# Three RMS norms: the scaling and the turn of a row tile as one product with a diagonal matrix

## The chip, the cores and the metric

The kernel runs on one core of one Trainium2 chip. The metric is the device time of one launch in microseconds. A core has TensorE (PE, matrix products, with PEld for its weight loads), VectorE (DVE), ScalarE (ACT), GpSimd (POOL) and SyncE (SP, which issues most transfers). Each works through its own list of instructions in order; semaphores let one wait for another.

## The reference

Two transformer-like blocks follow each other on an activation of 1024 rows by 1024 columns in f32. What matters here are its first three RMS norms and what reads them:

```python
def rmsnorm(x, g):
    var = jnp.mean(x * x, axis=-1, keepdims=True)
    return x * lax.rsqrt(var + 1e-6) * g

# first block
h = rmsnorm(x, ln1_g)                    # norm 1
proj = h @ w_in                          # mixers: convolutions, a gated linear recurrence
x = x + merged @ w_o
h = rmsnorm(x, ln2_g)                    # norm 2
x = x + (silu(h @ w_ffn_gate) * (h @ w_ffn_up)) @ w_ffn_down
x = rmsnorm(x, final_g)
# second block
h = rmsnorm(x, norm1_w)                  # norm 3
p = h @ w_in_2                           # SSD mixer, mLSTM mixer, w_out, a fourth norm
...                                      # routed experts, a last norm
```

## The kernel before

**Layout.** The 1024 rows are 8 row tiles of 128 rows (partitions) by 1024 columns. A matrix product contracts over partitions, so a norm has to hand on its result turned: 8 blocks of 128 columns (partitions) by 128 rows. Each result is also split into a rounded high part and the remainder, its low part, and `mm3` (lines 419 to 423) makes one precise product of three fast ones: high by high, high by low, low by high.

**A norm.** `norm_parts` (line 144) returns the steps of a norm as functions of the row tile t, and each of the three stages calls them in the order that suits it:
- `measure` (ACT): the sum of squares of the tile (L229) and its root (L231), as soon as the tile `x_tm` is there.
- `invert` (DVE, L281): the reciprocal of that deviation, `rstd`, one number per row.
- `scale` (ACT, L260): the tile times `rstd` into `big.xn`, which has two buffers. It waits for `s_rs` and, from tile 2 on, for the turn of tile t - 2 (`s_t`); it raises `s_xn`.
- `turn` (PE, L306): 8 transposes of 128x128 into a PSUM buffer, `big.turned`, of which there are two. It waits for `s_xn` and for the gain of tile t - 2; the last one raises `s_t`.
- `gained` (DVE, L291): the turned tile times the gain, from PSUM into one of four `xg` buffers; it raises `s_xg`.
- `high` (ACT, L266) and `low` (DVE, L297): the high part of `xg` and the remainder.
- `differences` (POOL, L322 to L327): four subtractions for each pair of tiles; they feed the seven-product scheme of the next stage.

**Norm 1** (`norm_transpose`, line 330) is the start of the kernel: eight loads from `x`, then per tile ACT does `measure(t)`, `scale(t - 1)`, `high(t - 2)`, and DVE `invert(t)`, `gained(t - 2)`, `low(t - 2)`. At tiles 4 and 5 both also split the first weights. PE turns tile t; from tile 4 on it puts 12 matmuls of the next stage's first weights behind each turn.

**Norm 2** (`add_product`, line 1119) follows the product with `w_o`. PE does the 48 matmuls of tile t and then the turn of tile t - 1; DVE adds each half of the product to the rows (L1219), which lie in two buffers; ACT measures, scales, and makes the high part of the tile before. SP stores the summed rows (L1165) and, once `s_xn` says that tile t has been scaled, loads tile t + 2 into its buffer (L1169). Its own queue is in order: the store of tile t + 1 stands behind that load.

**Norm 3** (`projections`, line 1727) begins with all rows in SBUF. PE turns tiles 0, 1 and 2, and then, for each t, does the product of tile t (24 matmuls, L421 to L423) and the turn of tile t + 3. The products' PSUM banks number four, and ACT frees the first (`row_out(0)`, L2093) only after `high(6)`. The next stage's weights are loaded when `low(7)` and all `differences` are done.

Each stage is a block of its own: its engines start when those of the block before are done. The functions that the diff touches, and what calls them:

Of the kernel before, what the change touches and what calls it, by code (L numbers as in the profile page):

```python
# [16 lines left out]
ACT = mybir.ActivationFunctionType  # L17
ALU = mybir.AluOpType
AX = mybir.AxisListType.X
P = 128  # L20
# [114 lines left out]
def norm_buffers(c, tag, kt, big):  # L135

    big.at = c.nc.sbuf_base
    big.xn = c.sb(f"{tag}_xn", [P, 2, kt * P])
    big.xg = c.sb(f"{tag}_xg", [P, 2, kt, P])
    big.turned = [c.ps(f"{tag}_turned{b}", [P, kt, P]) for b in range(2)]  # L140
    return big


def norm_parts(nc, c, tag, x_tm, gain_row, out_hl, x_dram=None, x_out=None, row_gain=None, rows_out=None, x_ready=None,
# [6 lines left out]
    tiles, d, held = tiles or x_tm.shape[1], x_tm.shape[2], x_tm.shape[1]  # L151
    kt = d // P
    ident = c.sb(f"{tag}_ident", [P, P])
# [7 lines left out]
    big = late or norm_buffers(c, tag, kt, Names())  # L161
# [14 lines left out]
    s_xn = c.sem(f"{tag}_scaled")  # L176
    s_t = c.sem(f"{tag}_transposed")
    s_xg = c.sem(f"{tag}_gained")
    s_hi = c.sem(f"{tag}_high")
    s_lo = c.sem(f"{tag}_low")  # L180
# [72 lines left out]
    def scale(act, t):  # L253

        act.wait_ge(s_rs, t + 1)
        if t >= 2:
            act.wait_ge(s_t, t - 1)
            if rows_out is not None:
                act.wait_ge(s_hr, t - 1)
        nc.scalar.activation(big.xn[:, t % 2, :], x_tm[:, t % held, :], ACT.Copy,  # L260
                             scale=rstd[:, tiles + t:tiles + t + 1]).then_inc(s_xn, 1)

    def high(act, t):
# [35 lines left out]
    def turn(pe, t):  # L299
        if t == 0:  # L300
            pe.wait_ge(s_id, 3)
        pe.wait_ge(s_xn, t + 1)
        if t >= 2:
            pe.wait_ge(s_xg, t - 1)
        for k in range(kt):
            last = nc.tensor.transpose(big.turned[t % 2][:, k, :], big.xn[:, t % 2, k * P:(k + 1) * P], ident[:])  # L306
        last.then_inc(s_t, 1)

    c.s_low, c.s_gained, c.s_scaled = s_lo, s_xg, s_xn
    if x_out is not None and rows_out is None:  # L310
        c.s_stored, c.s_finished = s_st, s_lo
    return loads, stores, pool_part, (measure_first, measure), scale, high, (norm_x, invert), gained, low, turn


# [15 lines left out]
def norm_transpose(nc, A, tag, x_tm, gain_row, x_dram, first):  # L330
# [8 lines left out]
    with ExitStack() as ctx:  # L339
        c = Core(nc, ctx)  # L340
        first.norm.turned = [c.ps(f"{tag}_turned{b}", [P, KT, P]) for b in range(2)]
        xg = first.norm.xg
        loads, _, on_pool, (_, measure), scale, high, (_, invert), gained, low, turn = norm_parts(
            nc, c, tag, x_tm, gain_row, None, x_dram, late=first.norm, square=first.norm.square, put=first.put,
            gained_free=lambda eng, t: eng.wait_ge(first.s_diff, 4 * (t // 2 + 1)))
# [773 lines left out]
def add_product(nc, tag, at, hl, pre, x_dram, norm, first, x_out):  # L1119
# [10 lines left out]
    with ExitStack() as ctx:  # L1130
        c = Core(nc, ctx)
        stage = pre.stage
        x_tm = c.sb(f"{tag}_x_rows", [P, NX, D])
# [4 lines left out]
        s_hi, s_lo, s_mm, s_add = c.sem(f"{tag}_w_high"), c.sem(f"{tag}_w_low"), c.sem(f"{tag}_products"), c.sem(f"{tag}_added")  # L1138
        big = Names()
# [3 lines left out]
        big.turned = [c.ps(f"{norm_tag}_turned{b}", [P, K, P]) for b in range(2)]  # L1143
        spot = lambda t: slice((t % 2 * T // 2 + t // 2) * P, (t % 2 * T // 2 + t // 2 + 1) * P)
        (loads, _, on_pool, (_, measure), scale, high, (_, invert), gained, low, turn) = norm_parts(
            nc, c, norm_tag, x_tm, gain_row, hl, tiles=T, x_ready=lambda eng, t: eng.wait_ge(s_add, 2 * t + 2), late=big,
            square=square, put=lambda a, t: (hl[:, a, :, spot(t)], lambda ap: ap),
            gained_free=lambda eng, t: eng.wait_ge(first.s_diff, 4 * (t // 2 + 1)))
        s_xn, first.s_gained, first.xg = c.s_scaled, c.s_gained, big.xg
        assert nc.sbuf_base <= first.raw_at  # L1150
        block = ctx.enter_context(nc.Block(no_gpsimd_drain=True))

# [3020 lines left out]
```

## Time and profile before

| what | us |
|---|---|
| median of 3 runs | 3349.15 (3346.33 to 3351.18) |
| profiled execution, its own time | 3362.79 |
| its span, from first to last instruction | 3361.0 |
| PE busy in the span | 3089.1 (92%) |
| DVE busy | 2116.1 (63%) |
| ACT busy | 1592.4 (47%) |
| POOL busy | 691.1 (21%) |
| mean granted TensorE clock | 0.96 of full speed |

The three norms end at about 52, 934 and 1688 us of the span. A record of a matmul lasts from its start to the modelled end of its result, so records overlap, and what one holds of TensorE is read from start to start. The granted clock is either 0.50 (1.2 GHz) or 1.00 (2.4 GHz); a number between them is a mean over a stretch that holds both.

### The profile page before, as it was taken

The page shows a single profiled execution, that of the slowest core. Times are in us where ns is not written, and L with a number is a line of the kernel's source. Part 1 is how long each engine was busy: PE and PEld are TensorE (multiplying, and loading weights), DVE is VectorE, ACT ScalarE, POOL GpSimd, SP SyncE. Part 2 cuts the span into 40 slices and gives each one's busy share as a digit, 9 for nine tenths or more (in the row PEclk, how much of TensorE's full clock was granted, in tenths as well). Part 3 has the DMA queues.
Part 4 walks back from the last instruction along what each step waited for, and adds up shares of the span by engine and source line. Part 5 has one row for each costly group of instructions (what it writes and reads, how often), then busy time and mean ns, then how long its engine had stood idle before and what let it go on. Part 6 is the DMA issues. An engine that isn't in the chain of part 4 may idle for free. (4 is left out here: it accounts for less than half of the span.)

```text
span 3361.0 us, 38475 instructions
## 1 busy us (share of the span) xinstructions
PE 3089.1 (92%) x13910; PEld 2504.5 (75%) x13910; DVE 2116.1 (63%) x2539; ACT 1592.4 (47%) x2275; POOL 691.1 (21%) x553
## 2 busy tenths in 40 slices
PE   6999999899999999999899999979868769999994
PEld 4777777687878888788778886767667658888883
DVE  6668677624354444433477775358566488999996
ACT  6544444412343333333444443334354258888883
POOL 4222222100232222000322221144132111111100
PEclk9999999999999999999899999989989879999997
DMA  3222232433222222634154333342153169999996
GB/s 92 68 83 77 83 108 70 160 122 111 90 75 94 76 75 82 235 115 145 72 121 123 101 107 109 110 185 112 54 181 120 47 242 374 383 378 374 381 374 232
DMA packets 374222, 516.06 MB, mean 154 GB/s; under 512 B 66832, under 2 KB 267536, under 8 KB 373040
## 3 DMA queue, kind: packets, MB, share of 16 engines
q1 hardware_dynamic: 355392, 463.49, 40.4%
q0 software_dynamic: 18672, 50.49, 4.1%
q8 instruction: 96, 1.57, 0.2%
q14 instruction: 62, 0.51, 0.0%
HBM read 441.41 MB, written 89.26 MB: 158 GB/s over the span
## 5 line engine op out<-in xcount | busy, mean ns | idle before, releaser
L3701 DVE TENSOR_TENSOR h_hl<-ex_stage,h_hl 128x1024 fp32r<-128x1024 f32 x256 | 306.9, 1221 | 48.5 <-ACT h_hl L3697 46.7
L3697 ACT ACTIVATE h_hl<-ex_stage 128x1024 fp32r<-128x1024 f32 x256 | 271.1, 1060 | 112.0 <-DMA ex_stage<-in_exp_w_up_dram 64.5
L421 PE MATMUL m_ps<-m_t,m_ring 128*128 128x512 f32 x432 | 173.5, 402 | 10.9 <-DVE m_sga L834 4.5
L422 PE MATMUL m_ps<-m_t,m_ring 128*128 128x512 f32 x432 | 169.6, 393 | 0.0
L423 PE MATMUL m_ps<-m_t,m_ring 128*128 128x512 f32 x432 | 169.5, 392 | 0.0
L3701 DVE TENSOR_TENSOR ex_w_hl<-ex_stage,ex_w_hl 128x1024 fp32r<-128x1024 f32 x128 | 152.6, 1223 | 5.0 <-ACT ex_w_hl L3697 4.8
L679 ACT ACTIVATE m_ring<-m_sums 128x512 fp32r<-128x512 f32 x108 | 67.6, 627 | 167.3 <-POOL m_sums L655 110.3
L3697 ACT ACTIVATE ex_w_hl<-ex_stage 128x1024 fp32r<-128x1024 f32 x128 | 133.1, 1055 | 25.3 <-DMA ex_stage<-in_exp_w_gate_dram 16.6
L421 PE MATMUL ff_ps<-ff_down_hl,ff_act_hl 128*128 128x512 f32 x352 | 138.8, 394 | 4.9 <-DVE ff_down_hl L1571 4.0
L422 PE MATMUL ff_ps<-ff_down_hl,ff_act_hl 128*128 128x512 f32 x352 | 137.9, 392 | 0.0
L423 PE MATMUL ff_ps<-ff_down_hl,ff_act_hl 128*128 128x512 f32 x352 | 137.9, 392 | 0.0
L421 PE MATMUL ff_ps<-ff_t_high,ff_ring 128*128 128x512 f32 x336 | 133.1, 396 | 0.9 <-DVE ff_up_odd L1556 0.9
L422 PE MATMUL ff_ps<-ff_t_low,ff_ring 128*128 128x512 f32 x336 | 133.0, 396 | 0.0
L423 PE MATMUL ff_ps<-ff_t_high,ff_ring 128*128 128x512 f32 x336 | 132.9, 396 | 0.0
L1537 DVE TENSOR_TENSOR ff_ring<-ff_stage,ff_ring 128x512 fp32r<-128x512 f32 x63 | 59.7, 948 | 109.5 <-ACT ff_ring L1459 108.7
L800 DVE TENSOR_TENSOR m_ring<-m_stage,m_ring 128x512 fp32r<-128x512 f32 x81 | 57.5, 710 | 99.0 <-ACT m_ring L679 98.7
L800 DVE TENSOR_TENSOR m_ring<-m_sums,m_ring 128x512 fp32r<-128x512 f32 x108 | 92.0, 852 | 41.4 <-ACT m_ring L679 39.5
L421 PE MATMUL ff_ps<-h_hl,ff_ring 128*128 128x512 f32 x284 | 112.2, 395 | 6.3 <-PEq L1130 6.3
L3753 POOL DMA_INDIRECT scratch_ys<-ex_ys,pair_rows x32 | 32.3, 1008 | 391.7 <-ACT ex_ys L3845 391.7
L422 PE MATMUL ff_ps<-h_hl,ff_ring 128*128 128x512 f32 x284 | 112.2, 395 | 0.0
L421 PE MATMUL m_ps<-h_hl,m_ring 128*128 128x512 f32 x248 | 103.7, 418 | 8.6 <-PEq L339 3.9
L423 PE MATMUL ff_ps<-h_hl,ff_ring 128*128 128x512 f32 x284 | 111.3, 392 | 0.0
(626 smaller groups left out, 9264.3 us busy)
## 6 DMA issues: line engine op xcount, KB each, us to landing
ex_stage<-in_exp_w_gate_dram SPq DMA_DIRECT2D x128, 512.0 KB, 5.4
ex_stage<-in_exp_w_up_dram SPq DMA_DIRECT2D x128, 512.0 KB, 6.2
ex_stage<-in_exp_w_down_dram SPq DMA_DIRECT2D x128, 512.0 KB, 6.3
m_stage<-in_w_in_dram SPq DMA_DIRECT2D x56, 512.0 KB, 5.2
ff_down_raw<-in_w_ffn_down_dram SPq DMA_DIRECT2D x44, 512.0 KB, 3.6
pc_stage<-in_w_in_dram SPq DMA_DIRECT2D x36, 512.0 KB, 5.1
ff_stage<-in_w_ffn_gate_dram SPq DMA_DIRECT2D x22, 512.0 KB, 3.8
ff_stage<-in_w_ffn_up_dram SPq DMA_DIRECT2D x22, 512.0 KB, 4.9
```

Of the source, the lines that this page charges most:

```text
L421: nc.tensor.matmul(out, w_hl[0], x_hl[0], start=first, stop=False, skip_group_check=further)
L422: nc.tensor.matmul(out, w_hl[0], x_hl[1], start=False, stop=False, skip_group_check=further)
L423: return nc.tensor.matmul(out, w_hl[1], x_hl[0], start=False, stop=last, skip_group_check=further)
L679: nc.scalar.activation(ring[:, slot(n), 0], block_of[p](q), ACT.Copy).then_inc(s_hi, 1)
L800: v.tensor_tensor(ring[:, slot(n), 1], block_of[p](q), f32(ring[:, slot(n), 0]), ALU.subtract).then_inc(s_lo, 1)
L1537: v.tensor_tensor(ring[:, slot(n), 1], block_of[p](q), f32(ring[:, slot(n), 0]), ALU.subtract).then_inc(s_lo, 1)
L3697: nc.scalar.activation(w_hl[u][:, 0], stage[:, s], ACT.Copy).then_inc(s_hi, 1)
L3701: nc.vector.tensor_tensor(w_hl[u][:, 1], stage[:, slot(e, u)], f32(w_hl[u][:, 0]), ALU.subtract).then_inc(s_lo, 1)
L3753: pool.indirect_dma_start(out=scr.ys, out_offset=bass.IndirectOffsetOnAxis(ap=scr.row[:, e:e + 1], axis=0), in_=ys[:, e % 2], in_offset=No ...
```

## The change

`scale` no longer scales the row tile. It scales the identity matrix, 128x128, by `rstd` per row: the first 128 columns of `big.xn` then hold a diagonal matrix of the reciprocal deviations. `turn` no longer transposes: each of its 8 instructions is a matrix product with the block of 128 columns of the row tile itself as the stationary operand and that diagonal matrix as the moving one, which gives the block turned and scaled. Both operands are f32. As TensorE now reads the row tile, the second norm's reload waits for the turn (`s_t`) and not for the scaling (`s_xn`).

```diff
@@ scale @@
-        nc.scalar.activation(big.xn[:, t % 2, :], x_tm[:, t % held, :], ACT.Copy,
+        nc.scalar.activation(big.xn[:, t % 2, 0:P], ident[:], ACT.Copy,
                              scale=rstd[:, tiles + t:tiles + t + 1]).then_inc(s_xn, 1)
@@ turn @@
         for k in range(kt):
-            last = nc.tensor.transpose(big.turned[t % 2][:, k, :], big.xn[:, t % 2, k * P:(k + 1) * P], ident[:])
+            last = nc.tensor.matmul(big.turned[t % 2][:, k, :], x_tm[:, t % held, k * P:(k + 1) * P], big.xn[:, t % 2, 0:P],
+                                    start=True, stop=True)
         last.then_inc(s_t, 1)
-    c.s_low, c.s_gained, c.s_scaled = s_lo, s_xg, s_xn
+    c.s_low, c.s_gained, c.s_turned = s_lo, s_xg, s_t
@@ add_product @@
-        s_xn, first.s_gained, first.xg = c.s_scaled, c.s_gained, big.xg
+        s_xn, first.s_gained, first.xg = c.s_turned, c.s_gained, big.xg
```

## Rows read from the trace of the kernel before

**Rows 1.** The page, part 1: busy us, share, instructions.

```profile
PE 3089.1 (92%) x13910; PEld 2504.5 (75%) x13910; DVE 2116.1 (63%) x2539; ACT 1592.4 (47%) x2275; POOL 691.1 (21%) x553
```

**Rows 2.** Windows in norm 2: stretch, length, busy of PE PEld DVE ACT POOL, clock, DMA.

```profile
860.00:870.00 10.00, 10.00 (x50) 8.37 (x49) 3.31 (x4) 3.63 (x5) 2.64 (x2) 1.00 0.27 93
```

**Rows 3.** Timeline of norm 1, one round: start, length, engine, line, operation.

```profile
21.45 1.13 ACT L260 ACTIVATE n_xn<-x_rows,n_rstd 128x1024 f32<-128x1024 f32 x1
21.66 1.21 DVE L291 TENSOR_TENSOR n_xg<-n_turned,n_gain 128x1024 f32<-128x1024 f32 x1
...
22.90 1.06 ACT L266 ACTIVATE h_hl<-n_xg 128x1024 fp32r<-128x1024 f32 x1 [0.31 <-DVE n_xg L291]
```

**Rows 4.** Timeline of norm 1: first turn, first products, turns 5 and 7, end.

```profile
12.12 1.94 PE L306 MATMUL n_turned<-n_ident,n_xn 128*128 128x128 f32 x8 [12.12 <-ACT n_xn L260]
...
31.15 0.80 PE L421 MATMUL m_ps<-h_hl,m_ring 128*128 128x512 f32 x1 [1.81 <-DVE h_hl L297]
...
35.41 1.04 PE L306 MATMUL n_turned<-n_ident,n_xn 128*128 128x128 f32 x8
...
42.78 1.04 PE L306 MATMUL n_turned<-n_ident,n_xn 128*128 128x128 f32 x8
...
44.26 1.21 DVE L291 TENSOR_TENSOR n_xg<-n_turned,n_gain 128x1024 f32<-128x1024 f32 x1
...
51.67 1.91 ACT L670 ACTIVATE m_t<-m_t_raw 128x2048 fp32r<-128x2048 f32 x1 [5.10 <-POOL m_t_raw L327]
```

**Rows 5.** Timeline of norm 3: first product, turn 6, its gain, fifth product, turn 7.

```profile
1628.90 0.78 PE L421 MATMUL pj_ps<-pj_w_hl,h_hl 128*128 128x512 f32 x1
...
1654.76 1.04 PE L306 MATMUL n_turned<-n_ident,n_xn 128*128 128x128 f32 x8
...
1656.79 1.21 DVE L291 TENSOR_TENSOR n_xg<-n_turned,n_gain 128x1024 f32<-128x1024 f32 x1
...
1659.62 0.79 PE L421 MATMUL pj_ps<-pj_w_hl,h_hl 128*128 128x512 f32 x1 [3.83 <-ACT pj_out L2093]
...
1668.06 1.03 PE L306 MATMUL n_turned<-n_ident,n_xn 128*128 128x128 f32 x8
```

**Rows 6.** Groups by line and form: count, busy us, mean ns, idle before.

```profile
L2661 ACT ACTIVATE sd_l<-sd_l,sd_neg_cum 128x128 f32<-128x128 f32 x112 | 34.3, 389 | 0.1
...
L3312 PE MATMUL ml_ps_t<-ml_queries,ml_keys 128*128 128x128 f32 x128 | 15.8, 277 | 1.6 <-DVE ml_yt L3235 1.6
```

**Rows 7.** Timeline of PE in the mLSTM stage, eight f32 products.

```profile
2422.89 2.00 PE L3312 MATMUL ml_ps_t<-ml_queries,ml_keys 128*128 128x128 f32 x16
```

**Rows 8.** Timeline of PE in norm 2, around the turn of tile 1.

```profile
863.33 0.39 PE L423 MATMUL wo_ps<-wo_w_hl,h_hl 128*128 128x512 f32 x1
863.56 1.03 PE L306 MATMUL n_turned<-n_ident,n_xn 128*128 128x128 f32 x8
...
864.89 0.40 PE L423 MATMUL wo_ps<-wo_w_hl,h_hl 128*128 128x512 f32 x1
```

**Rows 9.** Timelines of SP and DVE in norm 2: reload, addition of tile 2.

```profile
847.10 0.34 SPq L1169 DMA_DIRECT2D wo_x_rows<-in_x_dram  x1
...
858.38 0.69 DVE L1219 TENSOR_TENSOR wo_x_rows<-wo_x_rows,wo_ps 128x512 f32<-128x512 f32 x1 [0.56 <-PE wo_ps L423]
```

**Rows 10.** Transfers of norm 2: KB each, median us from issue to landing.

```profile
wo_x_rows<-in_x_dram SPq DMA_DIRECT2D x8, 512.0 KB, 3.2
```

**Rows 11.** Windows around clock changes, columns as in rows 2.

```profile
925.00:926.00 1.00, 0.00 (x0) 0.00 (x0) 0.98 (x2) 0.86 (x1) 0.00 (x0) 1.00 1.03 217
...
1618.00:1619.00 1.00, 0.28 (x2) 0.31 (x3) 0.00 (x0) 1.00 (x2) 0.00 (x0) 0.50 0.00 0
...
1659.00:1660.00 1.00, 0.38 (x1) 0.38 (x2) 0.88 (x1) 1.00 (x3) 0.92 (x2) 0.50 0.00 0
...
2222.00:2225.00 3.00, 3.00 (x16) 3.00 (x15) 0.00 (x0) 0.00 (x0) 3.00 (x3) 0.50 1.02 421
...
2229.00:2230.00 1.00, 0.85 (x8) 0.61 (x6) 1.00 (x2) 0.47 (x1) 0.00 (x0) 1.00 1.02 350
```

## The prediction

> **What bounds the kernel now.** I read the busy table first: TensorE works through 92% of the span [rows 1]. That is an average, so the three stages that hold the norms are read by themselves.
>
> In the second norm (the product with w_o, 836 to 923 us) TensorE never idles: 10.00 of 10.00 us in [rows 2], and the stage's other windows look the same. ScalarE works a third of that time there, so what it saves is worth nothing and what TensorE gets to do extra is paid in full.
>
> In the first norm (9 to 52 us) the timeline shows a ring between ScalarE and VectorE. ScalarE scales tile 3 at 21.45 (1.13 us, to 22.58); beside it VectorE multiplies the turned tile 2 by its gain (21.66 to 22.87); the next copy on ScalarE waits for that and starts at 22.90 [rows 3]. The scaling lies in the shadow of the gain. From 31.15 us TensorE starts weight products between the turns and is full until 46.6 us. The stage ends when the gain of tile 7 (44.26) has gone through four subtractions on GpSimd, and the copy at 51.67 may start [rows 4].
>
> In the third norm (1617 to 1688 us) TensorE runs a product of 24 matmuls per tile, with the turn of a later tile behind it. It has one long hole: turn 6 begins at 1654.76, the gain of that tile at 1656.79, and the fifth product only at 1659.62, 3.83 us late, because ScalarE frees its PSUM bank after the copy that waits for that gain. What follows (turn 7 at 1668.06, gain, GpSimd, loads, next products) hangs on this [rows 5].
>
> **The change part by part.** Durations are those of one profiled execution of 3362.79 us (span 3361.0), 13.6 us over the median of the runs, 3349.15; I add the sum of differences to the median.
>
> *ScalarE.* 24 scalings of 128x1024 (1.13 us) become scalings of 128x128. The nearest row, 128x128 with a scalar per row, takes 0.39 us [rows 6], so about 0.75 us each is saved, 18 us in all. It counts only where the turn waits for it: the first turn of norms 1 and 3 and the last of norm 2. In norm 1's ring it buys nothing, as the copy waits for the gain and not for the scaling.
>
> *TensorE.* 8 transposes of a tile become 8 f32 products with the diagonal matrix. A transpose leaves one record, an f32 product two: the mLSTM's 128x128 products show 128 records for 8 heads in 8 chunks [rows 6], and 8 of them take 16 records in 2.00 us [rows 7]. With 0.277 us for the last record, they start 0.115 us apart, so 8 products hold TensorE 16 x 0.115 = 1.84 us. The 8 transposes hold it 0.88 us: from the start of the matmul before them (863.33) to that of the third after them (864.89) pass 1.56 us, less 3 x 0.228 for the matmuls [rows 8]. So +0.96 us per turn; from below 0.86 (were the records as close as the transposes', 0.109 from (1.03 - 0.27) / 7), from above 1.12 (were the whole 2.00 paid). At the lower clock, where 8 transposes take 1.94 us and not 1.04 [rows 4], the products would take about twice 1.84, some 3.6 us.
>
> *Norm 2.* Seven turns stand between the products, six of them ahead of the last product's end. They move that end, and all behind it, by 6 x 0.96 = 5.8 us (5.2 to 6.7). The seventh runs while the last tile is summed and measured; the eighth starts 0.75 us earlier and takes 0.96 longer, and the gain behind it waits for VectorE's queue anyway. Taken: **+5.8**.
>
> *The moved wait.* SP now reloads a row buffer after the turn instead of the scaling. Behind it on SP's queue stands the store of the next tile, and VectorE's addition waits for the load. Tile 2's load went out at 847.10; it now goes out when turn 0 ends, about 853.7, and lands a median 3.2 us later, 856.9, where the addition was at 858.38 and moves to about 859.3 [rows 9, 10]. 2.4 us of cover are left, and TensorE needs that addition's bank four groups later, over 10 us on. Taken: 0; were a load twice as slow, VectorE would wait 0.8 us, and TensorE still not.
>
> *Norm 1.* The first turn, at 12.12, runs at the lower level by its 1.94 us. It grows by 1.7 and starts 0.75 earlier, so the first gain and the ring behind it slip 0.9 us. Later turns in the ring have room. From 31.15 on the turns 5, 6 and 7 are in TensorE's stream, 3 x 0.96 = 2.9. The gain of tile 7 began 0.44 us after its turn's end, so 0.4 of it is slack. Sum +3.3, if the clock stays as it was. But the first weight products, 12 matmuls, took 4.26 us (31.15 to the turn at 35.41): the one at 31.15 shows 0.80 us, and they are slow until 34 us [rows 4]; at 0.23 apiece they take 2.8. If real products in the turns have raised the clock by then, 1.5 comes back. Taken: **+1.9**.
>
> *Norm 3.* Again the clock decides. It was at 0.50 by 1618, some 2 us after TensorE's last product, and by 1659, some 4 us after the last product ahead of the hole; at 925 to 926, 2 to 3 us into a stop, it was still 1.00 [rows 11]. The fifth product took 8.4 us, from 1659.62 to turn 7, where its 24 take 5.5 at 0.228 apiece. If the turns' products raise the clock, the first product (1628.90, slow for its first 2.4 us) saves 1.4, and turn 3 then waits for its scaling. The four turns 3 to 6 add 3.8, and of the delay of turn 6 (about 2.9) 1.0 is slack before the gain: the fifth product starts 2.0 later, after a hole 1 us shorter. If it then runs fast, turn 7 ends where it did (2.0 + 1.0 - 2.9, about 0); if it runs slow as now, +2.9. With products in turn 6 the stop is 2.9 us, between those that the clock survived and those that it did not. Taken, as nothing places it closer: the middle, **+1.4**.
>
> That f32 products raise the clock is open. The 128x64 ones of the SSD stage kept TensorE busy for 6.8 us at 0.50 without a rise; 128x512 ones right after them brought it to 1.00 within 4 us [rows 11]. Those here are 128x128, between the two; transposes back to back from 12.12 to 16.4 us did not raise it. The Trainium skill (TensorE: Matmul & The Clock Gate, Part 4: PE-mode transpose) says that a transpose does not count as activity for the clock as a matmul does. The slow transposes agree; by that rule the forecast holds, and without it the first rival below.
>
> Sum: 5.8 + 1.9 + 1.4 = +9.1 us, hence 3358. No later stage gives it back: each starts at a block's end behind the one before, its loads too.
>
> **Rivals.**
> 1. *The turns' products leave the clock where the transposes did.* For it: the 128x64 row. Norm 1 costs 3.3; in norm 3 three slow turns start the first product 1.5 late, it runs slow as now, and the fifth one's end is 2.3 to 5.2 late, middle 3.7. Sum 5.8 + 3.3 + 3.7 = 12.8: 3362.
> 2. *The clock pays for the change* (not slower). If the turns keep TensorE at the upper level from norm 1's second turn on, through the first product of norm 3 and its hole, then norm 1 is down to about 1, norm 3 to 0 or just below, and with 0.86 per turn norm 2 to 5.2: +6, 3355, inside 0.2%. It decides at two places, the matmul at 31.15 and the one at 1659.62: both have to be short. Against it: turns leave TensorE idle half of norm 1, and a fall came after 2.1 us once.
> 3. *A later stage swallows it*: the expert stage moves weights almost without pause, and were its loads independent of the norms, the time would stay 3349. Against it: they are issued in that stage's own block.
> 4. *The reload in norm 2 becomes the wait.* A load that misses its addition, and with it the measuring and the turn, by 2 us on six tiles costs +12 on top: 3370. Against it stand the 2.4 us of cover.
>
> **How the numbers follow.** Forecast 0.47, 3358, its own range 3355.8 to 3360.5. Rival 1: 0.27. Rival 2: 0.17. Rival 3: 0.04. Rival 4: 0.05. The range 3353.5 to 3364 takes in the forecast, the first two rivals and the bounds of the turn. About 0.2% (6.7 us) is what a measurement of this kernel can tell from no change; the shown runs lie 4.9 us apart. Slower by more: the forecast nearly whole, rivals 1 and 4, 0.74. Within: rival 2, 3 and the forecast's lower edge, 0.22. Faster: 0.04, left for what I have not seen, since TensorE's toll in norm 2 stands against every gain.
>
> **What would show it.** Turn records double from 192 to 384; a turn takes about 2.0 us at the upper clock; the scaling takes 0.3 to 0.4; in norm 2 turn follows turn in 12.7 us instead of 11.8 with TensorE still full; the copy at 51.67 comes near 53.6; the matmul near 32 is short (near 0.48, not 0.80) if the clock has risen. It is wrong if f32 products in a turn are as short as transposes, if TensorE idles in norm 2, or if the third norm's end moves by more than 5 us either way.

## The result and the profile after

The changed kernel takes 3365.8 us (median of 4 runs, 3360.22 to 3370.5); the kernel before, timed beside it, 3347.74. The ratio is 1.0044, 95% interval 1.0026 to 1.0062: 8.7 to 20.8 us slower, where 3358 was forecast, +9.1. The direction was right and the size too small: this median lies 1.8 us above the range's end, that of a second set of seven runs (experiment 2, 3362.94) 1.1 below it.

The page of the changed kernel, part 1, beside [rows 1]:

```profile
PE 3090.8 (92%) x14102; PEld 2520.3 (75%) x14102; DVE 2122.7 (63%) x2539; ACT 1576.6 (47%) x2275; POOL 680.3 (20%) x553
```

TensorE has 192 instructions more, ScalarE is busy 15.8 us less: both what the diff says, and neither tells what it costs. The instructions of the turn (L306) and of the scaling (L260); columns are count, duration in ns (least, median, most), first and last start, form:

```profile
L306 PE MATMUL n_turned<-n_xn,x_rows x256: 270/275/579, 11.4 to 1678.8; 128*128 128x128 f32 x128
L306 PE MATMUL n_turned<-n_xn,wo_x_rows x128: 270/275/377, 854.2 to 935.2; 128*128 128x128 f32 x128
```

```profile
L260 ACT ACTIVATE n_xn<-n_ident,n_rstd x24: 384/386/403, 10.9 to 1662.2; 128x128 f32<-128x128 f32 x24
```

256 + 128 records for 24 turns: 16 each, where the transposes left 8. The scaling takes 0.39 us.

**Norm 2.** Timeline of TensorE around one turn, and a window of ten us (columns as in [rows 2]):

```profile
866.67 0.39 PE L424 MATMUL wo_ps<-wo_w_hl,h_hl 128*128 128x512 f32 x1
866.90 1.95 PE L306 MATMUL n_turned<-n_xn,wo_x_rows 128*128 128x128 f32 x16
868.60 0.48 PE L422 MATMUL wo_ps<-wo_w_hl,h_hl 128*128 128x512 f32 x1
868.92 0.40 PE L423 MATMUL wo_ps<-wo_w_hl,h_hl 128*128 128x512 f32 x1
869.15 0.39 PE L424 MATMUL wo_ps<-wo_w_hl,h_hl 128*128 128x512 f32 x1
```

```profile
868.00:878.00 10.00, 10.00 (x50) 8.39 (x49) 3.31 (x4) 2.73 (x5) 6.06 (x4) 1.00 0.34 105
```

Read as [rows 8] were: 869.15 - 866.67 = 2.48 us, less 3 x 0.228, is 1.80 us that the turn holds TensorE. Before it was 0.88. TensorE is still full, so each turn costs 0.92 us.

The moved wait, timelines of SP and DVE beside [rows 9]:

```profile
856.20 0.34 SPq L1170 DMA_DIRECT2D wo_x_rows<-in_x_dram  x1
...
861.73 0.69 DVE L1220 TENSOR_TENSOR wo_x_rows<-wo_x_rows,wo_ps 128x512 f32<-128x512 f32 x1 [1.45 <-PE wo_ps L424]
```

The addition of tile 2 waits for TensorE's product (`wo_ps`), not for the load.

**Norm 1.** Timeline; the lines answer to [rows 4], except the turns at 18.91 and 27.41:

```profile
11.40 5.24 PE L306 MATMUL n_turned<-n_xn,x_rows 128*128 128x128 f32 x32 [11.40 <-ACT n_xn L260]
18.91 2.05 PE L306 MATMUL n_turned<-n_xn,x_rows 128*128 128x128 f32 x16 [2.27 <-ACT n_xn L260]
...
27.41 3.21 PE L306 MATMUL n_turned<-n_xn,x_rows 128*128 128x128 f32 x16 [2.67 <-ACT n_xn L260]
...
31.94 0.80 PE L422 MATMUL m_ps<-h_hl,m_ring 128*128 128x512 f32 x1 [1.31 <-DVE h_hl L297]
...
45.36 1.95 PE L306 MATMUL n_turned<-n_xn,x_rows 128*128 128x128 f32 x16
...
47.34 1.23 DVE L291 TENSOR_TENSOR n_xg<-n_turned,n_gain 128x1024 f32<-128x1024 f32 x1 [0.66 <-PE n_turned L306]
...
54.76 1.92 ACT L671 ACTIVATE m_t<-m_t_raw 128x2048 fp32r<-128x2048 f32 x1 [5.10 <-POOL m_t_raw L328]
```

The turn at 18.91 takes 2.05 us: upper level. The one at 27.41 takes 3.21, and the first weight product, at 31.94, still shows 0.80. Two windows show the clock there and in norm 3's stop:

```profile
28.00:30.00 2.00, 2.00 (x13) 2.00 (x12) 1.46 (x3) 0.51 (x1) 0.47 (x1) 0.51 0.76 6
1632.00:1634.00 2.00, 0.52 (x2) 0.52 (x3) 2.00 (x4) 1.40 (x4) 0.00 (x0) 0.58 0.43 98
```

In this trace the clock rose while the products of the first turns ran, and it fell again (0.51) before the weight products began. The copy that ends the stage starts 3.1 us later than in [rows 4].

**Norm 3**, beside [rows 5]:

```profile
1625.68 3.82 PE L306 MATMUL n_turned<-n_xn,x_rows 128*128 128x128 f32 x32 [2.03 <-ACT n_xn L260]
1633.48 3.79 PE L306 MATMUL n_turned<-n_xn,x_rows 128*128 128x128 f32 x16 [3.99 <-ACT n_xn L260]
...
1665.22 1.95 PE L306 MATMUL n_turned<-n_xn,x_rows 128*128 128x128 f32 x16
...
1670.06 0.80 PE L422 MATMUL pj_ps<-pj_w_hl,h_hl 128*128 128x512 f32 x1 [2.89 <-ACT pj_out L2094]
...
1677.12 1.95 PE L306 MATMUL n_turned<-n_xn,x_rows 128*128 128x128 f32 x16
```

The first two turns run at the upper level (32 records in 3.82 us); in the 3.99 us until the third the clock falls (0.58). The hole ahead of the fifth product has shrunk from 3.83 to 2.89 us, yet the product begins slow (0.80 us). It is over after 7.06 us (1670.06 to turn 7), where before it took 8.44.

**The clock differs from trace to trace.** Two more traces have the same turns in norms 1 and 3: the changed kernel again (experiment 2) and products in these two norms alone (experiment 4). Norm 1 of the first, then norm 3 of the second:

```profile
31.98 0.50 PE L422 MATMUL m_ps<-h_hl,m_ring 128*128 128x512 f32 x1 [0.88 <-DVE h_hl L297]
...
34.89 1.95 PE L306 MATMUL n_turned<-n_xn,x_rows 128*128 128x128 f32 x16
...
53.47 1.92 ACT L671 ACTIVATE m_t<-m_t_raw 128x2048 fp32r<-128x2048 f32 x1 [5.09 <-POOL m_t_raw L328]
```

```profile
1666.41 0.50 PE L427 MATMUL pj_ps<-pj_w_hl,h_hl 128*128 128x512 f32 x1 [2.89 <-ACT pj_out L2099]
...
1671.99 1.95 PE L308 MATMUL n_turned<-n_xn,x_rows 128*128 128x128 f32 x16
```

In the first the 12 weight products take 2.91 us and not 4.23, and norm 1 ends at 53.5. In the second the clock lasts through the same hole of 2.89 us: the fifth product takes 5.58 us, and the whole norm 3 takes 72.0 us. So one and the same code meets either level at these two places.

### The profile page after: what moved, and what is told of

Same layout as the page of the kernel before. It is cut to its first block and busy times, and to the rows that moved or that the text cites. A ratio compares the mean times of both kernels' runs of the same rounds, so it can differ in the third digit from the quotient of the medians.

```text
span 3359.6 us, 38859 instructions
## 1 busy us (share of the span) xinstructions
PE 3090.8 (92%) x14102; PEld 2520.3 (75%) x14102; DVE 2122.7 (63%) x2539; ACT 1576.6 (47%) x2275; POOL 680.3 (20%) x553
## 5 line engine op out<-in xcount | busy, mean ns | idle before, releaser
L422 PE MATMUL n_turned<-pc_t_high,pc_ring 128*128 128x512 f32 x272 | 107.3, 394 | 3.0 <-DVE pc_x L2265 2.4
```

The source lines that it names most:

```text
L422: nc.tensor.matmul(out, w_hl[0], x_hl[0], start=first, stop=False, skip_group_check=further)
```

## The experiments

Where a stage's length is given it runs between starts of the same instructions in each trace: norm 1 to the copy at [rows 4]'s end, norm 2 from the first high part of w_o to the first high part of the feed-forward stage, norm 3 from the feed-forward stage's last addition to the next stage's first high part.

**1, 2. Each kernel once more.** No edit.

> The kernel before, unchanged, to learn how far executions of one and the same program scatter. Theory A (the change costs what TensorE's second records cost, the rest is scatter): ratio to the kernel before 1.000 within 0.002, and the time from the first expert weight copy on ScalarE to the end of the span differs between two traces of one program by several us (it was 673.1 us in the trace before and 664.4 in the trace after). Theory B (the change makes a later stage slower): this stretch comes out within 1 us of 673 again.

Measured: 1.0002 (0.9986 to 1.0017) of the kernel before. From the first expert weight copy to the end this trace takes 668.8 us: theory B, 673 again, falls.

> The changed kernel, unchanged. Theory A: 8 to 12 us over the kernel before (0.25 to 0.35%); first expert weight copy 7 to 9 us later than in a trace of the kernel before. Theory B: 15 to 20 us over the kernel before, as the first measurement's median has it, with the surplus over 8 us behind the first expert weight copy.

Measured: 1.0041 (1.0026 to 1.0055), 13.7 us, between the two theories. The excess over the forecast is not one bad sample. In the traces norm 2's stage takes 114.4 and 120.0 us.

**3, 4. Norm 2 alone, norms 1 and 3 alone.** In both kernels the form of the scaling and of the turn depends on the norm (below, the turn's part, against the kernel before); only the first has the moved wait.

```diff
-            last = nc.tensor.transpose(big.turned[t % 2][:, k, :], big.xn[:, t % 2, k * P:(k + 1) * P], ident[:])
+            if tag in ('n2',):        # the other kernel: ('n1', 'n3')
+                last = nc.tensor.matmul(big.turned[t % 2][:, k, :], x_tm[:, t % held, k * P:(k + 1) * P], ...)
+            else:
+                last = nc.tensor.transpose(...)
```

> Products with the diagonal matrix in norm 2 alone, transposes in norms 1 and 3. Theory A: six in-stream turns at 0.92 us each, the last product of norm 2 ends 5.5 us later than before, and the time is 5 to 6 us longer (0.16%). Theory C (the reload that now waits for the turn is what costs): TensorE shows idle time between the products of norm 2, and the end moves by more than 7 us.

Measured: 1.0026 (1.0016 to 1.0035), 8.7 us. In its trace norm 2's stage is 6.0 us longer than before (120.4 against 113.9 to 114.4), the other two norms are as before. The 8.7 us are more than the 5 to 6 that I expected; the interval, 5.4 to 11.7 us, reaches down to them.

> Products with the diagonal matrix in norms 1 and 3, transposes in norm 2. Theory A: norm 1's end 3 us later, norm 3 about 2.5 us longer, 3 to 6 us in all (0.1 to 0.17%). The clock theory (products in the turns give the change its money back at the clock): no change within 1 us. If norm 2's turns were the whole cost: 0.

Measured: 1.0016 (1.0003 to 1.003), 5.4 us; norm 2's stage takes 114.3, norm 1 ends at 55.4 and norm 3 takes 72.0. The two add up to the whole (8.7 + 5.4 against 13.7) within intervals that are some us wide: no sign that the parts hide or amplify each other.

**5. Norm 2 alone, each product issued twice.**

```diff
                 last = nc.tensor.matmul(big.turned[t % 2][:, k, :], x_tm[:, t % held, k * P:(k + 1) * P], ...)
+                last = nc.tensor.matmul(big.turned[t % 2][:, k, :], x_tm[:, t % held, k * P:(k + 1) * P], ...)
```

> Norm 2 alone with products, each issued twice into the same place (the second overwrites the first). Theory A (what TensorE does in the turns is paid in full): a turn holds TensorE 3.6 us, the last product of norm 2 ends 6 x 2.7 = 16 us later than before, and the time grows by 15 to 18 us (0.45 to 0.53%), 11 us more than with single products. If part of the turns' time were hidden, less than 11 more; if the toll drew a loss elsewhere along (norm 2 alone had cost 8.7 where 5.5 stood in the trace), more than 11.

Measured: 1.0055 (1.0036 to 1.0074), 18.4 us, and norm 2's stage 131.5 us, 11.1 more than with one product each. Each turn holds 1.8 us more for its 16 further records, and six turns stand ahead of the stage's end: 6 x 1.8 = 10.8. Norm 2's cost follows the number of records.

**6. The moved wait alone**, on the kernel before.

```diff
+    c.s_turned = s_t
...
-        s_xn, first.s_gained, first.xg = c.s_scaled, c.s_gained, big.xg
+        s_xn, first.s_gained, first.xg = c.s_turned, c.s_gained, big.xg
```

> The kernel before, with scaling and transposes as they were; only norm 2's reload of a row buffer waits for the turn. Theory A: no change (within 0.1%), TensorE idle in norm 2 as before. Theory C (the moved wait costs): 3 us or more of the 8.7 that norm 2 alone had cost.

Measured: 0.9998 (0.9986 to 1.0011); norm 2's stage 114.4. The moved wait shows no cost.

**7. ScalarE's saving alone.** Only the first 128 columns are scaled, and all eight transposes of a tile turn these.

```diff
-        nc.scalar.activation(big.xn[:, t % 2, :], x_tm[:, t % held, :], ACT.Copy,
+        nc.scalar.activation(big.xn[:, t % 2, 0:P], x_tm[:, t % held, 0:P], ACT.Copy,
...
-            last = nc.tensor.transpose(big.turned[t % 2][:, k, :], big.xn[:, t % 2, k * P:(k + 1) * P], ident[:])
+            last = nc.tensor.transpose(big.turned[t % 2][:, k, :], big.xn[:, t % 2, 0:P], ident[:])
```

> The kernel before, with transposes, but ScalarE scales only the first 128 columns of a tile and all 8 transposes turn these (7 of 8 column blocks of the norms' results are left out). This is ScalarE's saving alone. Theory A: its 18 us are worth under 2 us, as the ring of norm 1 waits for the gain and norm 2 for TensorE; norm 1 ends 0 to 0.8 us earlier. A theory by ScalarE's busy time: 18 us faster (0.5%).

Measured: 1.0204, which can't be used: the expert stage does more work there (products that no other trace has), presumably as the altered norms send other rows to other experts, and from TensorE's first product of that stage to the end pass 733 us against 662 and 666 in two traces of the kernel before. The trace of the norms can: norm 1 ends at 50.7 us (before, in these two, 51.7 and 51.5), norm 3 takes 69.2 (72.0 and 70.6). In this one trace ScalarE's saving is worth about 1 us in norm 1 and 1 to 3 in norm 3.

**8. Filler on the kernel before.** Products of the identity with itself, into a buffer of the turn that is free, in some of TensorE's stops.

```diff
+    def fill(pe, t, n):
+        pe.wait_ge(s_xg, t - 1)
+        for i in range(n):
+            nc.tensor.matmul(big.turned[t % 2][:, i % kt, :], ident[:], ident[:], start=True, stop=True)
```

> The kernel before, with transposes, plus f32 products of the identity with itself where TensorE idles in or right after a norm (before turns 2 to 4 of norm 1 and after its last product, after norm 2's last turn, before turn 2 and after turn 6 of norm 3); their results are overwritten. Theory A, clock part (products raise the clock where transposes do not): the matmul near 31 us of norm 1 takes 0.48 us instead of 0.80, the fifth product of norm 3 5.5 us instead of 8.4, and the time is 5 to 9 us shorter (0.15 to 0.27%). If the clock does not follow these products: no change, or slower by the fillers that are in the way.

Measured: 0.9991 (0.998 to 1.0002). Timeline of TensorE (L303 is the filler, the matmuls are the first of the feed-forward stage and the one that [rows 5] shows at 1659.62), and below it the first matmul of the feed-forward stage in the kernel before:

```profile
927.33 6.38 PE L303 MATMUL n_turned<-n_ident 128*128 128x128 f32 x48
934.12 0.47 PE L431 MATMUL ff_ps<-h_hl,ff_ring 128*128 128x512 f32 x1 [0.42 <-PEq L1140]
...
1654.23 3.29 PE L303 MATMUL n_turned<-n_ident 128*128 128x128 f32 x28
1658.84 0.50 PE L431 MATMUL pj_ps<-pj_w_hl,h_hl 128*128 128x512 f32 x1 [1.32 <-ACT pj_out L2104]
```

```profile
933.71 0.77 PE L421 MATMUL ff_ps<-h_hl,ff_ring 128*128 128x512 f32 x1 [6.26 <-PEq L1130]
```

The matmul behind the filler starts short: 0.47 and 0.50 where it was slow before (0.77, and 0.79 in [rows 5]). So f32 products of 128x128, put into a stop, raised or held the clock. In norm 1 the third turn ran at the upper level behind this filler (1.09 us, not 1.97), but the clock fell as the first weight product began, and the 12 took 4.45 us. Of the 5 to 9 us that I expected the timed runs show 3, with no change inside the interval.

**9, 10. Both kernels cut after the mLSTM stage.** The excess over the sum was still to be placed: ahead of the expert stage or in it.

```diff
 def routed_experts(nc, A, scr, hl, x_tm, out):
...
+            for t in range(scr.T):
+                sp.dma_start(out[t * P:(t + 1) * P, :], x_tm[:, t]).then_inc(s_out, 16)
+            sp.wait_ge(s_out, 16 * scr.T)
```

> Kernel before, ending after the mLSTM stage: the routed experts and the last norm are left out, and the rows that they would read are stored as the output. By the traces the expert stage begins at 2684 to 2688 us, so with the store some 2690 to 2705 us. By itself it tells nothing; it is the base for the same cut of the changed kernel, with the stage gone whose length differs by 4 us either way from run to run.

> The changed kernel, cut at the same place (no routed experts, no last norm). Theory A (the toll of TensorE's second records and of the clock is all there is, and the traces tell it right): 8 to 10 us above the cut kernel before, and what the whole kernels differ by beyond that (13 to 15 us) comes from the expert stage. Rival (the profiled runs of the kernel before are late in the first part, so the traces hide 5 us): 13 to 15 us above the cut kernel before, the whole difference ahead of the expert stage.

Measured: 2692.22 us (2687.98 to 2695.65, 5 runs) and 2706.16 us (2704.56 to 2708.87, 5 runs), 13.9 apart, with 8.9 us between the slowest of one and the fastest of the other. So the whole difference (13.7 us in experiment 2) is there ahead of the expert stage; theory A as I had put it (8 to 10 here, the rest in the experts) is wrong. The rival's number is right, its reason only in part: the norms of these two traces differ no more than those of the others, but a stage behind them does. The SSD stage, same code, in four traces (before, before cut, after, after cut; the window is the stage):

```profile
2214.20:2370.20 156.00, 139.61 (x664) 104.60 (x662) 131.48 (x115) 72.65 (x175) 69.71 (x29) 0.88 0.38 143
```

```profile
2210.80:2358.90 148.10, 130.87 (x666) 101.10 (x664) 132.24 (x114) 72.83 (x176) 67.50 (x29) 0.93 0.39 151
```

```profile
2222.10:2375.20 153.10, 132.26 (x665) 102.33 (x663) 133.61 (x114) 72.88 (x176) 66.13 (x29) 0.91 0.38 146
```

```profile
2224.20:2375.90 151.70, 132.57 (x666) 102.83 (x664) 136.15 (x114) 72.83 (x175) 66.08 (x29) 0.91 0.38 145
```

Column 2 is its length, the third from the end its granted clock. With the same instructions (664 to 666 records of TensorE's) the stage takes 148 to 156 us, the longer the lower the mean clock. What makes the clock differ there isn't shown.

**11, 12. Filler without a gap, on both kernels.** `fill` as in 8, also ahead of the first turn and behind turn 4 of norm 1, ahead of norm 2's last turn, and ahead of norm 3's first three:

```diff
+    fills = {'n1': {0: 20, 2: 4, 3: 6, 4: 8}, 'n2': {7: 10}, 'n3': {0: 10, 1: 4, 2: 18}}.get(tag, {})
...
+        fill(pe, t, fills.get(t, 0))
...
+                if t == MID:
+                    c.fill(pe, t + 1, 8)
```

> Kernel before with its transposes, and f32 128x128 products of the identity with itself, into a turned buffer that is free, put into TensorE's stops: 20 ahead of the first turn of norm 1, 4, 6 and 8 ahead of turns 2 to 4, 8 after turn 4 and 16 at its end; 10 ahead of norm 2's last turn and 24 behind it; 10, 4 and 18 ahead of norm 3's first three turns, 14 in its long hole. Clock theory (such products hold the upper level, and the loss in norm 1 was a fall between turn 4 and the first weight product): first turn 1.1 us instead of 1.94, the weight products from 31 us on short from the first (0.40), the copy that ends norm 1 at 49.5 to 50.5 instead of 51.5; norm 3's first turns 1.1 us, its fifth product fast; in all 4 to 7 us faster than before (ratio 0.998 to 0.999). Rival (the clock falls all the same, or the filler delays the turns): norm 1 ends at 51.5 or later, time within 2 us of before.

Measured: 0.9993 (0.998 to 1.0005). The turns of norms 1 and 3 and the products behind them are at the upper level but for two stretches: the second turn of norm 1 (1.97 us, clock 0.57 from 14 to 16 us) and the filler ahead of the weight products (28 to 31 us, 0.50 to 0.66). Norm 1 ends at 50.9, 0.4 later than expected, as that filler ran slow and the first weight product began at 31.34; norm 3 takes 68.5 us instead of 70.6 to 72.0. Its profiled execution, the fastest of its twelve, reaches the experts at 2674.8 us, 9.5 to 13 us earlier than three without filler; the timed runs show 2.3 us, an interval with no change in it. No version here beats the kernel before by more than the measurement can tell.

> The changed kernel with the same kind of filler products in TensorE's stops (fewer where its turns are longer). With the clock held in both, what is left between this and the kernel before with filler is the toll of the products alone. Forecast's own terms then: norm 1 ends 3 x 0.96 - 0.4 = 2.5 us behind the filled kernel before (near 52.5, not 54.8), norm 2 takes 5.3 to 5.8 more, norm 3 1 to 3 more; in all 9 to 11 us over the filled kernel before, 3 to 6 over the kernel before. Rival (norm 1's slip was the ring between ScalarE and VectorE, not the clock): norm 1 still ends at 54 or later.

Measured: 1.0036 (1.0023 to 1.005); 15.6 us over the filled kernel before by the medians, more than the 9 to 11 that I expected. In the two traces the edited stages differ by what I expected in sum, though not term by term: 1.0 in norm 1, 5.5 in norm 2 and 4.3 in norm 3, together 10.8. The rest lies in stages that neither edit touches (2.6 in the mixers and 3.2 in the feed-forward stage among them). Timeline and windows of its norms 1 and 3 (L313 the turn, L303 the filler):

```profile
25.81 2.05 PE L313 MATMUL n_turned<-n_xn,x_rows 128*128 128x128 f32 x16 [0.89 <-ACT n_xn L261]
27.91 2.05 PE L303 MATMUL n_turned<-n_ident 128*128 128x128 f32 x16
30.34 0.51 PE L433 MATMUL m_ps<-h_hl,m_ring 128*128 128x512 f32 x1 [0.39 <-DVE h_hl L298]
...
33.26 1.95 PE L313 MATMUL n_turned<-n_xn,x_rows 128*128 128x128 f32 x16
...
51.85 1.92 ACT L682 ACTIVATE m_t<-m_t_raw 128x2048 fp32r<-128x2048 f32 x1 [5.10 <-POOL m_t_raw L336]
```

```profile
28.00:30.00 2.00, 1.96 (x16) 1.76 (x16) 1.02 (x1) 2.00 (x3) 2.00 (x2) 1.00 0.85 6
1632.00:1634.00 2.00, 1.74 (x15) 1.74 (x16) 1.18 (x2) 0.99 (x2) 0.00 (x0) 1.00 0.42 123
```

The two windows that stood at 0.51 and 0.58 in the first trace of the changed kernel now stand at 1.00. The first weight product comes 1.6 us sooner (30.34, not 31.94), its 12 matmuls take 2.92 us (to 33.26), not 4.23, and norm 1 ends 2.9 us earlier than in that trace (1.6 earlier than in the second). The rival, by which the slip was the ring's alone, falls. In norm 3 the change still costs 4.3 us with the clock up in both (72.8 against 68.5): four turns in the stream at 0.92 and a little.

## Why the prediction was right, and where not

**Right: the toll in norm 2.** Forecast 0.96 us a turn, 5.8 in all; measured 0.92, and the stage grew by 4.3 to 6.5 us (118.7 to 120.4, four traces with the change, against 113.9 to 114.4, four without). It is the second record: 16 records hold TensorE 1.80 us, 8 of the transposes 0.88, about 0.11 us apiece either way, and with each product issued twice (experiment 5) the cost grows as the records do.

**Right: the moved wait.** Tile 2's reload now goes out at 856.20 and takes longer than I assumed, 4.2 us in the median instead of 3.2; that is 860.4, where the addition ran at 861.73. 1.3 us of cover were left, not 2.4; the addition waited for TensorE all the same, and experiment 6 found no cost. Rival 4 falls.

**Mis-sized: norm 1**, forecast +1.9, measured +2.6 (mean of three traces against four: 53.5 to 55.1, before 51.5 to 52.4). The term that was too small is the one behind "If real products in the turns have raised the clock by then, 1.5 comes back." They did raise it, in the first two turns of every trace. In the first trace it had fallen again during turn 4 (0.51 from 28 to 30 us), the first 12 matmuls took 4.23 us as before, and the sum without that gain, +3.3, is what this trace shows (3.1); in the traces of experiments 4 and 10 the clock fell as the weight products began, with the same outcome (4.42 and 4.45 us for the 12, norm 1's end at 55.4 and 55.1). In the trace of experiment 2 the gain came (2.91 us), and norm 1 ended 1.6 us behind the mean of the kernel before. So the forecast's two sums, with the gain and without, both occur, and I had counted the gain as sure. Experiment 12 closes the gap ahead of the weight products, and the 1.3 us come (2.92 instead of 4.23), with 1.6 more from the turns ahead. The mechanism stood; I asked whether the clock would rise, not whether it would last through the ring's own waits, 2.3 and 2.7 us between turns.

**Transposes and the clock.** The forecast took it that the turns' products raise the clock and the transposes don't. Most traces agree: the first five turns of [rows 4]'s trace take 1.94 to 1.97 us each, the lower level, while products in their place, or filler beside them, brought the upper one in each trace. Two traces do not. In experiment 7's norm 3, 16 transposes ran one behind the other, and with nothing else on TensorE the clock rose:

```profile
1617.04 3.67 PE L306 MATMUL n_turned<-n_ident,n_xn 128*128 128x128 f32 x16 [2.03 <-ACT n_xn L260]
```

```profile
1618.00:1620.00 2.00, 2.00 (x11) 1.73 (x10) 2.00 (x4) 0.74 (x2) 0.00 (x0) 0.50 0.37 76
1621.00:1623.00 2.00, 0.00 (x0) 0.00 (x0) 1.40 (x2) 2.00 (x4) 0.00 (x0) 1.00 0.48 133
```

In experiment 3's norm 1, with transposes too, it rose during the second turn (1.69 us) and was down again in the third. The Trainium skill (TensorE: Matmul & The Clock Gate, Part 4: PE-mode transpose) says that the clock does not go up to its full level for transposes, as they do not count as busy in the way that other matmuls do. In seven traces with transposes and no filler, 12 of the 14 starts of norms 1 and 3 agree; the two above do not, and there the measurement decides. Whether products differ from transposes by their kind, or by keeping TensorE busy longer (16 records a turn and not 8), no run separates.

**Mis-sized: norm 3**, forecast +1.4 between 0 and 2.9, measured +2.8 (73.8 to 74.6 in three traces against 70.6 to 72.0). The hole came out at 2.89 us as forecast, and the open question, whether the clock survives it, was answered both ways. In the three traces of the changed kernel it did not (0.50 at 1670 us in the first), and the fifth product took 7.06 to 7.24 us; before it had taken 8.44 and, in the trace of experiment 1, 7.21. In experiment 4 it did, the product took 5.58, and the stage 72.0 us, near the forecast's lower end. The first product, which I had counted on as fast, was slow in two of the changed kernel's traces, where the clock fell in the 3.99 us wait ahead of turn 2, and fast in experiments 2 and 4; the stage took 73.8 in the one and 72.0 in the other, so this alone does not account for the excess.

**What the sum left out: the stages behind.** The forecast added up the three norms only, "No later stage gives it back". The norms' stages now sum to 2.6 + 5.4 + 2.8 = 10.8 us. The other stages ahead of the experts, none of them edited, in four traces with transposes (before, 1, 6, 9) and three with products (after, 2, 10):

| stage | transposes, us | products, us | means differ by |
|---|---|---|---|
| mixers | 772.2 to 774.0 | 772.7 to 775.0 | +0.7 |
| feed-forward | 675.2 to 676.3 | 675.9 to 676.1 | +0.1 |
| projections | 515.9 to 516.7 | 514.1 to 514.8 | -1.9 |
| to the SSD stage | 9.2 to 9.9 | 9.9 to 10.8 | +0.7 |
| SSD | 148.1 to 156.6 | 151.7 to 153.1 | -1.6 |
| to the mLSTM stage | 73.1 to 74.0 | 74.6 to 75.6 | +1.4 |
| mLSTM | 190.9 to 191.1 | 192.5 to 193.7 | +1.9 |

They add 1.3 us, in all 12.1, against 13.9 timed in the cut kernels. The SSD stage decides: three of the four traces with transposes drew its long form (155.7 to 156.6), the one of the cut kernel the short one (148.1; others lie between, 153.9 in experiment 11); with the short one in each, its difference would be +4.4 instead of -1.6 and the sum 18.1. The timed 13.9 lies between. How often a timed execution draws which can't be seen, as only one of each set is profiled. What is shown is that the cost ahead of the experts is 13.9, that the edited stages are 10.8 longer by the traces, and that one unedited stage varies by 8 us from trace to trace of the same code. So some 3 us of the 13.9 have no shown cause. The mLSTM stage is longer in all three traces with products in every norm, but this need not be the change: with products in norm 2 alone (experiment 3) it took 189.1 us, and with transposes and filler (8 and 11) 192.5 and 192.1. Its clock, 0.91 to 0.93 without and 0.90 to 0.93 with products, doesn't settle it.

**The rivals.** Rival 1 (clock left where the transposes had it, 12.8 us) comes closest in size, and is wrong in its reason: the clock did rise, and part of the 13.9 lies in other stages than those that it counted. Rival 2 asked for two short products; no trace of the changed kernel has both. In the first, both matmuls are slow (0.80 near 32 and near 1670), in experiment 2 the first is short and the fifth product of norm 3 takes 7.24 us. Rival 3 is out: nothing was swallowed.

## What to carry to other kernels

Where TensorE is full, count what an edit issues there by start-to-start distance, and ignore what it frees on an engine with room: a fused scale that replaces one-pass transposes by two-record f32 products cost 0.92 us per 8 blocks at the upper clock. A gain through the clock needs two things shown from the timeline, that the new work raises it and that no stop between that work and the matmul to be sped up lets it fall. Look at more than one trace for this: the same code met either level here. For 0.3%, time the stages behind the edit as well: cutting both kernels behind the edit gave the difference with five runs and no overlap.

## What the runs showed of the hardware

- f32 products of 128x128 raised the clock in the first two turns of norm 1 in every trace that has them there: the third turn took 2.05 us, where a turn at the lower level (norm 3, 1633.48) took 3.79. Transposes in the same place mostly did not (1.97 us in the third turn), but in two traces the clock rose during transposes alone (experiments 3 and 7). Filler of f32 products held it at 1.00 through the stop ahead of norm 3's third turn (experiment 12), in which it fell without filler (0.58 after a wait of 3.99 us; in experiment 2, after 3.55 us, it had not).
- A hole of 2.89 us in norm 3 ended with the clock down or falling in three traces and still up in one (experiment 4).
- The clock can be low in a stretch that is itself full: from 28 to 30 us, in norm 1's turn 4 of the changed kernel, TensorE was busy all of the 2 us at 0.51, after a wait of 2.67 us ahead of that turn.
- The same SSD instructions took 148.1 us at a mean clock of 0.93 and 156.0 at 0.88.
